# A two-phase encoder kernel on eight cores: 46 of the samples' 64 spectral tiles and their 18 second-step units moved into the main loop, one per main tile

## The chip, the cores and the metric

The kernel runs on 8 cores of one Trainium2 chip, the same program on each core, every core with its own batch elements (one prompt, two samples). There is no traffic between cores. The metric is the device time of the slowest core in microseconds. Of one execution there is a profile of the slowest core: TensorE (PE; PEld is its weight load), VectorE (DVE), ScalarE (ACT), GpSimd (POOL) and SyncE (SP, which here only issues DMAs).

## The reference, cut to what matters

```python
h = rmsnorm(x, g_norm)
z = h @ w_in                       # u_f, gate_f, q/k/v, gate_na, q_ca, gate_ca, three merge gates
y_f  = (fourier_mix(u_f) * silu(gate_f)) @ w_f_out     # Re(FFT2 over positions and the 96 channels of a group)
y_na = (neighborhood_attention(q, k, v, rpb) * silu(gate_na)) @ w_na_out
y_ca = (memory_attention(q_ca, mem k, mem v) * silu(gate_ca)) @ w_ca_out
merged = sigmoid(g0) * y_f + sigmoid(g1) * y_na + sigmoid(g2) * y_ca
x = x + merged @ w_out             # then the final rmsnorm
```

Per core there are one prompt of 8192 tokens and two samples of 4096, 1024 channels each, with 256 memory tokens per sequence. The Fourier branch mixes over all positions of a sequence, so it needs the whole sequence before its first output; the rest needs only neighbouring rows.

## The kernel before, in words

**The spectral phase** computes the Fourier mix as a two-step transform over the positions. A position is row r times 64 plus column c. A *spectral tile* takes one column c (128 rows: the prompt's, or both samples' 64 each) with all 1024 channels. `pe_T` multiplies it by the first DFT matrix `F1`, already scaled by the row norms (8 matmuls of 128x128, banks 0 to 3); VectorE evicts the result to `HS` (`dve_H`); `pe_proj` multiplies by `Wp`, the Fourier channels of w_in times the channel DFT (8 matmuls of 128x392); ScalarE evicts to `GS` (`act_d`), and `g_store` writes it to DRAM, `gd`. Tiles go in pairs v: SP loads a pair of x tiles (1 MB) into the four-deep ring `X2` (`x_load`), ScalarE squares (`act_square`), GpSimd adds eps and takes the power -0.5, VectorE casts (`dve_cast`) and scales `F1` (`dve_f1`). 67 pairs, 134 tiles: 0 to 63 the prompt, 64 to 69 the memory tokens (`pe_kv` makes keys and values, `km_store` stores them), 70 to 133 the samples.

**Second-step units.** A unit takes four of the first transform's frequencies over the 64 columns: loads from `gd` (`g_load`, into the ring `GC`), 16 matmuls of 64x196 against the table `Rt` (`pe_unit2`), and evictions to `YN` and, mirrored, `YM` (`evict_unit2`, half on ACT, half on DVE), which `y_store` writes to DRAM. The prompt has 17 units (J = 0 to 16), the samples 9 each (J = 17 to 34). The prompt's units run at tiles 78, 81, ... 126, one in every third (`TILE_OF`, L163). The samples' 18 run in the main part's four prologue steps (`PRO`, L165), after the table has been copied within SBUF (L745), for their layout uses other rows of it.

**Meanwhile** GpSimd loads `w_in` in 16 halves into `Win` (`pool_weights`, one every third pair), and six attention tables pass through `EBS` (load, exp on ACT, multiply on DVE), one in every fourth tile from 84 on.

**The main loop** runs over `OFFS`, i = -4 to 128, as a software pipeline: iteration i does the merge of tile i (six gate projections of 512 columns with six branch products, `pe_gate` and `pe_branch`), the queries, scores and gates of tile n = i + 1, the keys and values of tile f = i + 4, and the output product of tile i - 1. i = -4 to -1 are the prologue. There is no scheduler: each engine's order is written out by hand and held together by counted semaphores, so a wait stops everything behind it on that engine. Banks 4 to 7 (`BS`) take scores, keys, values and attention outputs in turn, bank 3 (`BX`) queries, small gates and the output product.

**SP's order in iteration i** (L1229 to L1258): transpose of `mrg` to `mT`; transpose of `xn` to `hT`; load of `xe`; transpose of `ab` to `abT` (which branch products 2 to 5 need); loads of `ybuf`, the spectral result of tile i + 2; load of `xl`, the residual row block of tile i; transpose of `fb` to `FT`. `xl` is a ring of two: `XL[i % 2]` is loaded in iteration i after the store of tile i - 2 from it has landed (L1251), is added to in iteration i + 1 and stored by GpSimd at the end of that iteration (L1183).

**PE's order in iteration i**: gate and branch 0, memory output, queries, gate and branch 1, first scores, gate 2, first half of the output product, branch 2, keys (`kp`), memory queries (`cp`), gate and branch 3, the other scores, gate and branch 4, second half of the output product, values and small gates, gate and branch 5, the rest.

Of the kernel before, what the change touches and what calls it, by code (L numbers as in the profile page):

```python
# [6 lines left out]
F32 = mybir.dt.float32  # L7
# [9 lines left out]
SCRATCH = 8192  # L17
BASE = 8320
# [9 lines left out]
def _consts():  # L28
# [21 lines left out]
    rt[:, :65, 1, 0], rt[:, :65, 1, 1] = np.sin(th), np.cos(th)  # L50
    order = list(range(0, 33, 2)) + list(range(1, 33, 2))
# [69 lines left out]
NPAIR, NTILE = 67, 134  # L121
# [13 lines left out]
def _mpos(J, i):  # L135
    return (2 - (J - 1) % 3) * 4 if i == 0 else (2 - J % 3) * 4 + 4 - i


def _mirrored(J, half):
    kind, b, j = UNITS[J]  # L140
    H = KINDS[kind]['H']
    out = []
    for kk in range(2):
        i = 2 * kk + half
        if i < len(_k1s(J)) and 0 < 4 * j + i < H - 1:
            out.append((kk, _mpos(J, i)))
    if len(out) == 2 and out[0][1] != out[1][1] + 2:
        return [out[:1], out[1:]]
    return [out] if out else []


def _has_mirror(J):
    return len(_k1s(J)) == 4


T_EV = [[1 + len(_mirrored(J, h)) if len(_k1s(J)) > h else 0 for h in range(2)] for J in range(len(UNITS))]
# [4 lines left out]
N_GC = [sum(1 + (len(_k1s(k)) > 1) for k in range(J + 1) if k % 2 == J % 2) for J in range(len(UNITS))]  # L161
N_YM = [sum(_has_mirror(k) for k in range(J) if k % 3 == J % 3) for J in range(len(UNITS))]
TILE_OF = {78 + 3 * J: J for J in range(17)}  # L163
TILE_OF_J = [78 + 3 * J for J in range(17)]
PRO = {-4: range(17, 22), -3: range(22, 27), -2: range(27, 31), -1: range(31, 35)}  # L165
NU = len(UNITS)
SEQ_LH = ((128, 65), (64, 33), (64, 33))
N_YB = [sum(4 if k < 64 else 8 for k in range(n + 1) if k % 2 == n % 2) for n in range(NT_ALL)]
GST = [sum(w % 3 == r for w in range(32)) for r in range(3)]
GST_ALL = [sum(w % 3 == r for w in range(64)) for r in range(3)]  # L170


def build_nc():
# [34 lines left out]
    with ExitStack() as es:  # L208
# [13 lines left out]
        o_L, o_T, o_M = 88064, 121856, 142336  # L222
        Win = [at('Win%d' % k, 11008 * k, [128, 5504], BF16) for k in range(8)]
        Wo = at('Wo', o_L, [128, 8, D], BF16)
        Wf = at('Wf', o_L + 17408, [128, 3, D], BF16)
        Wn = at('Wn', o_L + 23552, [128, 3, D], BF16)
        Wc = at('Wc', o_L + 29696, [128, 2, D], BF16)
# [14 lines left out]
        JK = ring('junk', [o_M + 40960, o_M + 75712], [128, D], BF16)  # L242
        F1S = ring('f1s', [o_M + 43008 + 256 * i for i in range(4)], [128, 128], BF16)
        HS = ring('hs', [o_M + 44032 + 2048 * i for i in range(2)], [128, 8, 128], BF16)
        Wp = at('Wp', o_M + 48128, [128, 8, 392], BF16)
        GS = ring('gs', [o_M + 54400 + 1568 * i for i in range(3)], [128, 2, 392], BF16)
        GC = ring('gc', [o_M + 59104 + 3136 * i for i in range(2)], [128, 2, 2, 392], BF16)
        YN = ring('yn', [o_M + 65376 + 1568 * i for i in range(2)], [128, 4, 196], BF16)
        YM = at('ym', o_M + 68512, [128, 12, 196], BF16)
        ident = at('ident', o_M + 73216, [128, 128], BF16)  # L250
        F1 = {k: at('f1_' + k, o_M + 73472 + 512 * i, [128, 128], F32) for i, k in enumerate('psm')}
        cs96 = at('cs96', o_M + 75008, [96, 98], BF16)
        Wf1 = at('Wf1', o_M + 59104, [128, 8, 384], BF16)
        WFT = ring('WfT', [o_M + 65376, o_M + 66400], [96, 4, 128], BF16)
        gn_t = at('gn_t', o_M + 75232, [128, 8], F32)
        gmm_t = at('gmm_t', o_M + 75264, [128, 8], F32)
        SA = ring('sa', [o_M + 75328 + 32 * i for i in range(4)], [128, 2], F32)
        SS = ring('ss', [o_M + o for o in (75232, 75264, 75296, 75488)], [128, 1], F32)
        SSF = ring('ssf', [o_M + 75520 + 32 * i for i in range(2)], [128, 1], F32)
        RDN = at('rdn', o_M + 75584, [128, 6], F32)  # L260
        RDC = at('rdc', o_M + 75616, [128, 6], F32)
# [25 lines left out]
        JF = at('jf', o_M + 71392, [128, D], BF16)  # L287
# [3 lines left out]
        mh = at('mh', o_M + 75648, [128, 2], F32)  # L291
        ep = at('ep', o_M + 75680, [128, 2], F32)
        THF = at('thf', o_M + 75712, [128, 384], F32)
# [13 lines left out]
        s_gc = [sem('g_loaded%d' % i) for i in range(2)]  # L307
        s_yn = [sem('y_natural_stored%d' % i) for i in range(2)]
# [13 lines left out]
        s_rc = sem('R_copied')  # L322
# [22 lines left out]
        TB = lambda J: (6, 7) if J < 17 or J % 2 == 0 else (0, 1)  # L345
# [57 lines left out]
        def pe_unit2(pe, J):  # L403
# [6 lines left out]
            if J == 17:  # L410
                pe.wait_ge(s_rc, 16)
                pe.wait_ge(a_ht, 2 * NTILE)
            pe.wait_ge(s_gc[J % 2], 16 * N_GC[J])
            done = J if J <= 17 else J - 1
            W(pe, t_ea, T_A[done])
            W(pe, t_ed, T_D[done])
            for kk in range(2):
                for s_ in range(2):
                    for ri in range(2):
                        for p in range(2):  # L420
                            i = 2 * kk + p
# [33 lines left out]
        def evict_unit2(en, which, J):  # L455
# [6 lines left out]
            W(en, s_yn[J % 2], 16 * (J // 2))  # L462
            src = bk[TB(J)[half]][:, 0:392].rearrange("p (k c) -> p k c", k=2)
            evict(en, which, YN[J % 2][:, half:half + 2 * n - 1:2, :], src[:, 0:n, :])
            W(en, s_ym[J % 3], 16 * N_YM[J])
            if half == 0 and J >= 1:
                W(en, s_ym[(J - 1) % 3], 16 * N_YM[J - 1])
            for run in _mirrored(J, half):
                i0, lo = run[0][0], run[-1][1]
                if len(run) == 2:  # L470
                    evict(en, which, YM[:, lo:lo + 3:2, :][:, ::-1, :], src)
                else:
                    evict(en, which, YM[:, lo, :], src[:, i0, :])

        def y_store(act, J):
            kind, bb, j = UNITS[J]
            n = len(_k1s(J))
            act.wait_ge(t_ea, T_A[J + 1])  # L480
            W(act, t_ed, T_D[J + 1])
            sq = 0 if kind == 'p' else 1 + bb
            act.dma_start(out=ynd[sq][:, 4 * j:4 * j + n, :], in_=YN[J % 2][:, 0:n, :]).then_inc(s_yn[J % 2], 16)
            if J >= 1 and _has_mirror(J - 1):
                H, Lq = KINDS[kind]['H'], KINDS[kind]['L'] // 4
                jm = j - 1
                t0 = 1 if 4 * jm + 4 == H - 1 else 0
# [843 lines left out]
```

## Time and profile before

| | |
|---|---|
| time, three runs | 4216.15, 4295.25 (median), 4347.66 us |
| the profiled execution | 4224.52 us, its span 4223.0 us (8 cores: 4204.4 to 4223.0 us) |
| PE busy | 3958.7 us, 94% (34880 matmuls) |
| DVE, ACT, POOL busy | 2548.6 us, 1880.5 us, 324.8 us |
| DMA | 456.59 MB, mean 108 GB/s |
| first second-step unit, last spectral product, first gate of the main loop | 285.7, 470.98, 594.93 us |

The span runs from the first to the last instruction of the slowest core. Rows are read as: line, engine, operation, output<-input by the program's names, count, then busy time and mean. An idle time is put down to what ended it. The granted clock is the share of TensorE's full speed (2.4 GHz) that was granted. The strips divide a stretch into 40 equal slices, each digit the busy share in tenths.

### The profile page before, as it was taken

The numbers are of one execution on the slowest core, as the hardware profiler recorded it, in microseconds if no ns is written. First come the engines' busy times: TensorE is split into PE (matmuls) and PEld (weight loads), VectorE is DVE, ScalarE is ACT, GpSimd is POOL, SyncE is SP. The second block draws the span as 40 slices with busy tenths as digits, with TensorE's granted clock in tenths as the row PEclk, the third lists the DMA queues.
The fourth block names the chain that finished last, engine by engine and source line by source line (L and its number), as shares of the span: only waits on it lengthen the run. The fifth ranks groups of instructions, "written<-read, shape, count | busy, mean of one in ns | idle before, by whom it ended". The sixth has DMA issues, their size and how long they took to land.

```text
span 4223.0 us, 102478 instructions; the slowest of 8 cores (4204.4 to 4223.0 us)
## 1 busy us (share of the span) xinstructions
PE 3958.7 (94%) x34880; PEld 2341.5 (55%) x34880; DVE 2548.6 (60%) x4653; ACT 1880.5 (45%) x3807; POOL 324.8 (8%) x560
## 2 busy tenths in 40 slices
PE   5666469999999999999999999999999999999998
PEld 3344345555555555555555555555555555555554
DVE  5667436566666666665666566666666665666665
ACT  4445334444444444444444444444444444444443
POOL 2222100000000000000000000000000000000000
PEclk9889779999999999999999999999999999999999
DMA  8999853343333334333333333334333433333332
GB/s 218 248 245 285 223 135 81 85 95 91 83 87 95 89 80 92 95 85 82 94 92 82 89 95 89 80 91 95 89 79 94 97 83 84 95 89 82 90 82 59
DMA packets 561365, 456.59 MB, mean 108 GB/s; under 512 B 460384, under 2 KB 497440, under 8 KB 552224
## 3 DMA queue, kind: packets, MB, share of 16 engines
q1 hardware_dynamic: 516096, 337.47, 34.1%
q0 software_dynamic: 25904, 86.86, 7.5%
q10 hardware_dynamic: 18864, 25.70, 1.7%
q8 instruction: 300, 4.92, 0.5%
q14 instruction: 201, 1.65, 0.1%
HBM read 274.34 MB, written 93.59 MB: 87 GB/s over the span
## 4 chain that ended last, share of the span: by engine, by line
PE 86%; DMA 9%; issue 2%; DVE 2%; ACT 1%; POOL 1%; SPq 1%; ACTq 0%; DVEq 0%; POOLq 0%
PE ps L766 46%; PE ps L772 11%; PE ps L793 10%; PE ps L821 10%; PE ps L803 3%; PE ps L933 3%; DMA gc<-gd_p 2%; DMA gd_p<-gs 2%; PE ps L383 1%; DMA rs<-c_rt 1%; DMA yn<-yn 1%; PE ps L845 1%; PE ps L816 1%; DMA ym<-ym 1%; DMA Wf<-w_in 1%
## 5 line engine op out<-in xcount | busy, mean ns | idle before, releaser
L766 PE MATMUL ps<-Win,hT 128*128 128x512 bf16 (+2 forms) x10240 | 2089.2, 353 | 5.6 <-DVE xl L1138 4.5
L766 PEld LDWEIGHTS ps<-Win,hT 128*128 128x128 bf16 x10240 | 953.9, 98 | 842.4 <-issue 33.5
L1053 DVE SCALAR_TENSOR_TENSOR tr<-tr,ps 128x512 f32<-128x512 f32 x512 | 351.9, 687 | 684.2 <-PE ps L793 510.9
L772 PE MATMUL ps<-hT,Win 128*128 128x128 bf16 x8192 | 505.2, 220 | 11.1 <-ACT yn L451 11.1
L772 PEld LDWEIGHTS ps<-hT,Win 128*128 128x128 bf16 x8192 | 475.5, 98 | 42.6 <-issue 12.6
L821 PE MATMUL ps<-Wo,mT 128*128 128x512 bf16 x2048 | 487.2, 381 | 6.7 <-DMA mT<-mrg 5.7
L952 ACT ACTIVATE tr<-ps 128x512 f32<-128x512 f32 x512 | 307.0, 600 | 152.1 <-PE ps L766 149.6
L952 ACT ACTIVATE ta<-ps 128x512 f32<-128x512 f32 x256 | 153.2, 599 | 444.4 <-PE ps L766 444.4
L821 PEld LDWEIGHTS ps<-Wo,mT 128*128 128x128 bf16 x2048 | 200.8, 98 | 251.3 <-issue 11.4
L1003 ACT ACTIVATE Pn<-ps 128x512 bf16<-128x512 f32 x512 | 260.0, 588 | 8.7 <-PE ps L803 8.7
L1053 DVE SCALAR_TENSOR_TENSOR ta<-ta,ps 128x512 f32<-128x512 f32 x256 | 174.7, 682 | 119.7 <-ACT ta L952 119.1
L1030 ACT ACTIVATE thf<-ps 128x384 f32<-128x384 f32 x128 | 62.9, 491 | 408.1 <-PE ps L766 408.1
L1075 DVE TENSOR_TENSOR Pn<-Pn,Tful 128x768 bf16<-128x768 bf16 x396 | 207.5, 553 | 60.7 <-ACT Pn L1021 43.7
L383 PE MATMUL ps<-Wp,hs 128*128 128x392 bf16 x1024 | 205.1, 346 | 37.8 <-DVE hs L572 27.5
L1008 ACT ACTIVATE kT<-ps 128x384 bf16<-128x384 f32 x128 | 62.9, 491 | 352.2 <-PE ps L772 350.5
L1062 DVE TENSOR_TENSOR mrg<-ta,tr 128x512 bf16<-128x512 f32 x256 | 177.2, 692 | 63.8 <-DVE tr L1053 63.8
L793 PE MATMUL ps<-Wn,abT 128*128 128x512 bf16 x768 | 207.5, 379 | 1.2 <-DMA abT<-ab 1.1
L793 PE MATMUL ps<-Wf,FT 128*128 128x512 bf16 x768 | 207.5, 379 | 0.9 <-DMA FT<-fb 0.9
L1178 POOL TENSOR_TENSOR ss<-ss,mh 128x1 f32<-128x1 f32 x124 | 69.3, 559 | 1764.0 <-DVE ss L1079 1764.0
L1058 DVE TENSOR_TENSOR ta<-ta,tr 128x512 f32<-128x512 f32 x256 | 177.2, 692 | 26.7
L1147 DVE SCALAR_TENSOR_TENSOR thf<-thf,ps 128x384 f32<-128x384 f32 x128 | 70.9, 554 | 173.9 <-ACT thf L1030 173.9
L572 DVE CAST hs<-ps 128x512 bf16<-128x512 f32 x256 | 163.9, 680 | 7.3 <-PE ps L373 7.3
(115 smaller groups left out, 4474.1 us busy)
## 6 DMA issues: line engine op xcount, KB each, us to landing
xl<-xp SPq DMA_DIRECT2D x66, 512.0 KB, 3.4
x<-xp SPq DMA_DIRECT2D x32, 1024.0 KB, 15.2
x<-xs SPq DMA_DIRECT2D x32, 1024.0 KB, 15.3
yp<-xl POOLq DMA_DIRECT2D x64, 512.0 KB, 3.5
xe<-xs SPq DMA_DIRECT2D x64, 512.0 KB, 3.7
xl<-xs SPq DMA_DIRECT2D x64, 512.0 KB, 3.9
ys<-xl POOLq DMA_DIRECT2D x64, 512.0 KB, 3.3
xe<-xp SPq DMA_DIRECT2D x61, 512.0 KB, 3.8
```

What stands on the lines that cost most here:

```text
L383: mm = pe.matmul(bk[4 + a % 2][:, 0:392], lhsT=HS[u % 2][:, k, :], rhs=Wp[:, k, :], start=(k == 0), stop=(k == 7))
L572: dve.tensor_copy(out=HS[u % 2][:, 4 * h:4 * h + 4, :], in_=src).then_inc(a_ht, 1)
L766: mm = pe.matmul(bk[bank][:, 0:n_], lhsT=h[:, k, :], rhs=Win[k][:, col:col + n_], start=(k == 0), stop=(k == 7))
L772: mm = pe.matmul(bk[bank][:, ch * 128:(ch + 1) * 128], lhsT=Win[k][:, col + ch * 128:col + (ch + 1) * 128], rhs=h[:, k, :], start=(k == 0) ...
L793: mm = pe.matmul(bk[BY], lhsT=a_[:, kc, :], rhs=w_[:, kc, half * 512:(half + 1) * 512], start=(kc == 0), stop=(kc == nkc - 1))
L821: mm = pe.matmul(bk[BX], lhsT=MTP[:, k, :], rhs=Wo[:, k, half * 512:(half + 1) * 512], start=(k == 0), stop=(k == 7))
L952: act.activation(out=dst, in_=bk[BG[u % 2]], func=AF.Tanh, scale=0.5).then_inc(m_t, 1)
L1003: act.activation(out=PN[:, par, 4 * ab:4 * ab + 4, :].rearrange("p u q -> p (u q)"), in_=bk[BS[par][ab]], func=AF.Exp, scale=0.125).then_i ...
L1053: dve.scalar_tensor_tensor(out=dst, in0=dst, scalar=1.0, in1=bk[BY], op0=ALU.add, op1=ALU.mult).then_inc(m_m, 1)
L1058: dve.tensor_tensor(out=TA[half], in0=TA[half], in1=TR[half], op=ALU.add).then_inc(m_a, 1)
L1062: dve.tensor_tensor(out=MG[:, half * 512:(half + 1) * 512], in0=TA[half], in1=TR[half], op=ALU.add).then_inc(m_a, 1)
L1075: dve.tensor_tensor(out=p4, in0=p4, in1=tab.rearrange("p (r h) j q -> p r h (j q)", r=2), op=ALU.mult).then_inc(m_p, 1)
```

## The change

It moves work, and computes the same. In particular:

- The spectral phase has 44 pairs (88 tiles) instead of 67: the prompt's 64, the memory's 6 and the samples' first 18. The prompt's units run at tiles 70 to 86, one per tile, through rings of three `GC`, three `YN` and three `YM`. The table loads through `EBS` come one per two tiles from 76 on; the `Win` loads are spread over 16 of the first 41 pairs; the loads of `gf_t` and `gn_b` come after the last tile. `Rt` is not copied.
- Main iterations i = 0 to 45 each do one sample tile q = i (`_c_tile`): SP loads x into `XL[i % 2]`, ahead of the residual's own load, once the store of tile i - 2 has landed; ACT squares; POOL adds eps and takes the power; DVE casts to `CX` and scales `CF`; PE does the first product into banks 4 and 7 after the memory queries; DVE evicts to `CH`; PE does the second product after gate 3 into bank 7; ACT copies to `CG`; SP stores.
- Main iterations i = 48 to 65 each do one sample unit (`_c_unit`): POOL loads the unit's own slice of a table from DRAM into `UR` (cast from f32), SP loads `UG`, PE does the 16 matmuls at the same place, ACT and DVE evict to `UY` and `UM`, SP stores.
- `THF` shares its buffer with `THN`, `JF` is replaced by `XN`; the branch weights are loaded after the prompt's last unit. Where the SBUF tiles lie is changed throughout.

The diff, cut to its core:

```diff
-NPAIR, NTILE = 67, 134
+NSP = 9
+NPAIR = 35 + NSP
+NTILE = 2 * NPAIR
+NCM = 64 - 2 * NSP
+UNIT_I0 = 48
...
-TILE_OF = {78 + 3 * J: J for J in range(17)}
-PRO = {-4: range(17, 22), -3: range(22, 27), -2: range(27, 31), -1: range(31, 35)}
+TILE_OF_J = [70 + J for J in range(17)]
+WIN_AT = {1 + (21 * j) // 8: j for j in range(16)}
...
+def _c_tile(i):
+    return i if 0 <= i < NCM else None
+def _c_unit(i):
+    return 17 + i - UNIT_I0 if UNIT_I0 <= i < UNIT_I0 + 18 else None
...
@@ pe_main
+                q, J = _c_tile(i), _c_unit(i)
+                if q is not None:
                     pe.wait_ge(m_e, e_a(n, 3))
+                    pe.wait_ge(c_cb, q + 1)
+                    pe.wait_ge(c_f1, q + 1)
+                    for h in range(2):
+                        for c in range(4):
+                            mm = pe.matmul(bk[BS[h][h]][:, c * 128:(c + 1) * 128], lhsT=CX[:, (4 * h + c) * 128:(4 * h + c + 1) * 128], rhs=CF, start=True, stop=True)
+                        mm.then_inc(c_T, 1)
+                if J is not None:
+                    pe.wait_ge(m_e, e_a(n, 3))
+                    pe.wait_ge(u_g, 16 * N_GCM[J])
+                    pe.wait_ge(u_r, 16 * (J - 16))
+                    pe_unit_s(pe, J)
+                pe_gate(pe, i, 3)
+                if q is not None:
+                    pe.wait_ge(c_ht, 2 * q + 2)
+                    for k in range(8):
+                        mm = pe.matmul(bk[BS[1][1]][:, 0:392], lhsT=CH[:, k, :], rhs=Wp[:, k, :], start=(k == 0), stop=(k == 7))
+                    mm.then_inc(c_pj, 1)
+                pe_branch(pe, i, 3)
                 if A:
                     pe.wait_ge(m_e, e_a(n, 3))
+                    if J is not None:
+                        pe.wait_ge(u_ea, U_A[J + 1])
+                        pe.wait_ge(u_ed, U_D[J + 1])
...
+                    if q is not None:
+                        pe.wait_ge(c_d, q + 1)
                     for hc in range(4):
                         mm = pe_mem_score(pe, hc)
@@ act_main, after the four exps and before tanh 2
+                if q is not None:
+                    act.wait_ge(c_x[q % 2], 16 * (q // 2 + 1))
+                    W(act, c_T, 2 * q)
+                    act.activation(out=CX, in_=XL[i % 2], func=AF.Square, scale=1.0 / 32, accum_out=CA[q % 2]).then_inc(c_sq, 1)
@@ act_main, after tanh 3
+                if q is not None:
+                    act.wait_ge(c_pj, q + 1)
+                    W(act, c_gs, 16 * q)
+                    act.activation(out=CG, in_=bk[BS[1][1]][:, 0:392], func=AF.Copy).then_inc(c_d, 1)
@@ dve_main
                 dve_unit(dve, i, 1)
+                if q is not None:
+                    dve.wait_ge(c_sq, q + 1)
+                    dve.tensor_copy(out=CX, in_=XL[i % 2]).then_inc(c_cb, 1)
                 dve_unit(dve, i, 2)
+                if q is not None:
+                    dve.wait_ge(c_rs, q + 1)
+                    W(dve, c_T, 2 * q)
+                    dve.tensor_scalar(out=CF, in0=F1['s'], scalar1=CA[q % 2], scalar2=None, op0=ALU.mult).then_inc(c_f1, 1)
...
+                if q is not None:
+                    W(dve, c_pj, q)
+                    for h in range(2):
+                        dve.wait_ge(c_T, 2 * q + h + 1)
+                        dve.tensor_copy(out=CH[:, 4 * h:4 * h + 4, :], in_=bk[BS[h][h]].rearrange("p (k t) -> p k t", k=4)).then_inc(c_ht, 1)
+                if J is not None:
+                    evict_unit_s(dve, 'd', J)
@@ pool_main
+                if J is not None:
+                    pool.wait_ge(c_pj, NCM)
+                    W(pool, u_pe, J - 17)
+                    j = UNITS[J][2]
+                    m = 2 if j < 8 else 1
+                    pool.dma_start(out=UR[:, 0:m].rearrange("p m r d k -> p (m r d k)"), in_=cst['rs'][:, 1024 * j:1024 * j + 512 * m]).then_inc(u_r, 16)
@@ sp_main, after the transpose of mrg and before that of xn
+                q, J = _c_tile(i), _c_unit(i)
+                if q is not None:
+                    W(sp, m_out[i % 2], 16 * (i // 2))
+                    sp.dma_start(out=XL[i % 2], in_=xs_c[:, 2 * NSP + q, :]).then_inc(c_x[q % 2], 16)
+                if J is not None:
+                    sp_unit_load(sp, J)
...
                 if 0 <= i < NT_ALL:
                     W(sp, m_out[i % 2], 16 * (i // 2))
+                    if q is not None:
+                        sp.wait_ge(c_cb, q + 1)
                     sp.dma_start(out=XL[i % 2], in_=rows_of([xp, xs[0], xs[1]], i)).then_inc(m_xl[i % 2], 16)
+                if q is not None:
+                    sp.wait_ge(c_d, q + 1)
+                    sp.dma_start(out=gd['s'][:, 2 * NSP + q, :], in_=CG).then_inc(c_gs, 16)
+                if J is not None:
+                    sp_unit_store(sp, J)
```

## Rows read from the trace of the kernel before

**Rows 1.** The page's head and its strip of the granted clock, 40 slices.

```profile
span 4223.0 us, 102478 instructions; the slowest of 8 cores (4204.4 to 4223.0 us)
...
PEclk9889779999999999999999999999999999999999
```

**Rows 2.** By stretch: us, PE, PEld, DVE, ACT, POOL, PEclk, DMA, GB/s.

```profile
266.00:476.00 210.00, 149.09 (x1245) 93.03 (x1242) 144.28 (x254) 112.09 (x226) 44.48 (x65) 0.91 0.93 264
476.00:595.00 119.00, 46.52 (x505) 35.80 (x506) 28.45 (x53) 28.53 (x67) 8.33 (x17) 0.63 0.75 175
595.00:4160.00 3565.00, 3557.09 (x31603) 2087.67 (x31600) 2191.83 (x4019) 1605.61 (x3248) 208.77 (x373) 1.00 0.37 88
```

**Rows 3.** DMA view, 280 to 440 us: queues; median us to landing.

```profile
q1 hardware_dynamic: 12069, 32.50, 72.0%
q10 hardware_dynamic: 7034, 9.81, 16.8%
q0 software_dynamic: 604, 2.43, 10.3%
...
gc<-gd_p SPq DMA_DIRECT2D x28, 196.0 KB, 14.5
```

**Rows 4.** Groups by line, 280 to 440 us: busy, mean ns | idle.

```profile
L572 DVE CAST hs<-ps 128x512 bf16<-128x512 f32 x90 | 57.6, 680 | 1.1 <-PE ps L373 1.1
L508 ACT ACTIVATE junk<-x 128x1024 bf16<-128x1024 f32 x44 | 46.3, 1053 | 7.9 <-issue 4.1 <-DMA x<-xs 2.2 <-DVE f1s L559 1.6
...
L553 DVE CAST xb<-x 128x2048 bf16<-128x2048 f32 x22 | 26.7, 1215 | 0.0
...
L453 DVE CAST yn<-ps 128x392 bf16<-128x392 f32 x15 | 8.4, 563 | 31.9 <-PE ps L430 31.9
```

**Rows 5.** Timeline of PE, 425 to 625 us: start us, us, line, op.

```profile
435.93 0.85 PE L430 MATMUL ps<-gc,Rt 64*128 64x196 bf16 x16
436.72 0.62 PE L373 MATMUL ps<-f1s,xb 128*128 128x128 bf16 x8
...
454.85 1.49 PE L383 MATMUL ps<-Wp,hs 128*128 128x392 bf16 x8 [0.51 <-DVE hs L572]
456.17 0.61 PE L373 MATMUL ps<-f1s,xb 128*128 128x128 bf16 x8
456.62 1.49 PE L383 MATMUL ps<-Wp,hs 128*128 128x392 bf16 x8
...
578.30 2.72 PE L772 MATMUL ps<-hT,Win 128*128 128x128 bf16 x24 [11.10 <-ACT yn L451]
...
594.93 1.89 PE L766 MATMUL ps<-Win,hT 128*128 128x512 bf16 x8
```

**Rows 6.** Chain of waits, 470 to 595 us, its shares by line.

```profile
by line: DMA yn<-yn 28.5%; DMA ym<-ym 22.3%; DMA Rt<-Rt 10.5%; SPq L1222 9.7%; issue 6.4%; DMA gc<-gd_s 3.6%; DMA FT<-fb 2.8%; PE ps L772 2.6%; PE ps L766 2.2%; ACTq L483 2.1%; ACT yn L451 1.8%; PE ps L430 1.2%; DVE xn L1084 1.0%; PE ps L80
```

**Rows 7.** Chain of waits in one main iteration: start, us, what.

```profile
1055.77 0.65 PE ps L793 x3
...
1058.65 1.51 PE ps L766 x7
```

**Rows 8.** Timeline of the same iteration: start us, us, engine, line, op.

```profile
1045.82 0.58 POOL L1183 DMA_DIRECT2D yp<-xl  x1 [3.18 <-DVE xl L1158]
...
1051.17 1.20 SPq L1247 DMA_TRANSPOSE abT<-ab  x1
...
1052.59 2.03 ACT L1003 ACTIVATE Pn<-ps 128x512 bf16<-128x512 f32 x4
...
1056.53 0.69 DVE L1053 SCALAR_TENSOR_TENSOR tr<-tr,ps 128x512 f32<-128x512 f32 x1 [4.21 <-PE ps L793]
```

**Rows 9.** DMA view, 1044.9 to 1056.9 us: slices of 0.3 us, landings.

```profile
DMA  0399984899857999439899500995033435938799
...
yp<-xl POOLq DMA_DIRECT2D x1, 512.0 KB, 3.2
...
abT<-ab SPq DMA_TRANSPOSE x1, 2.6
```

More of the change, by code:

```diff
@@ L132, in _k1s, with _mir_rows @@
     return list(range(4 * j, min(4 * j + 4, H)))
-def _mpos(J, i):
-    return (2 - (J - 1) % 3) * 4 if i == 0 else (2 - J % 3) * 4 + 4 - i
-def _mirrored(J, half):
+def _mir_rows(J):
     kind, b, j = UNITS[J]
[L141 to L156, printed above, removed]
+    return 0 if len(_k1s(J)) < 4 else (3 if j == 0 else 4)
+T_EV = [[(1 + (_mir_rows(J) > 0)) if len(_k1s(J)) > h else 0 for h in range(2)] for J in range(len(UNITS))]
+N_YS = [sum(J % 3 == r for J in range(17)) for r in range(3)]
+N_YMS = [sum(J % 3 == r for J in range(16)) for r in range(3)]
 T_A = [sum(T_EV[k][0] for k in range(J)) for J in range(len(UNITS) + 1)]
@@ L247, in build_nc @@
[L247 to L261, printed above, removed]
+        GS = ring('gs', [o_M + 48128 + 1568 * i for i in range(3)], [128, 2, 392], BF16)
@@ L817, in pe_mem_score, with pe_unit_s @@
             return mm
+        def pe_unit_s(pe, J):
+            n = len(_k1s(J))
+            for kk in range(2):
+                for s_ in range(2):
+                    for ri in range(2):
+                        for p in range(2):
+                            i = 2 * kk + p
+                            if i >= n:
+                                continue
+                            k1 = _k1s(J)[i]
+                            both = 0 < k1 < 32
+                            if s_ and not both:
+                                continue
+                            mm = pe.matmul(bk[BS[p][p]][:, kk * 196:kk * 196 + 196], lhsT=UR[64 * p:64 * p + 64, kk, 2 * ri + s_, :, :].rearrange("c d k -> c (d k)"), rhs=UG[64 * p:64 * p + 64, kk, s_, 196 * ri:196 * ri + 196], start=(s_ == 0 and ri == 0), stop=(ri == 1 and (s_ == 1 or not both)))
+            mm.then_inc(u_pe, 1)
         def pe_out(pe, i, half):
@@ L952, in act_tanh_unit, with evict_s, evict_unit_s @@
             act.activation(out=dst, in_=bk[BG[u % 2]], func=AF.Tanh, scale=0.5).then_inc(m_t, 1)
+        def evict_s(en, which, out, in_):
+            if which == 'a':
+                en.activation(out=out, in_=in_, func=AF.Copy).then_inc(u_ea, 1)
+            else:
+                en.tensor_copy(out=out, in_=in_).then_inc(u_ed, 1)
+        def evict_unit_s(en, which, J):
+            half = 'ad'.index(which)
+            n = (len(_k1s(J)) + 1 - half) // 2
+            if n == 0:
+                return
+            en.wait_ge(u_pe, J - 16)
+            W(en, u_yn, 16 * (J - 17))
+            src = bk[BS[half][half]][:, 0:392].rearrange("p (k c) -> p k c", k=2)
+            evict_s(en, which, UY[:, half:half + 2 * n - 1:2, :], src[:, 0:n, :])
+            if _mir_rows(J):
+                W(en, u_ym, 16 * sum(_mir_rows(k) > 0 for k in range(17, J)))
+                if _mir_rows(J) == 3 and half == 0:
+                    evict_s(en, which, UM[:, 1, :], src[:, 1, :])
+                else:
+                    evict_s(en, which, UM[:, 1 - half:4 - half:2, :][:, ::-1, :], src)
         def act_half(act, par):
```

280 lines of the change are left out of this document (157 added, 123 removed).

## The prediction

> **What bounds the kernel now.** I read the page first: its strips show two regimes [rows 1]. The granted clock is near full from the seventh slice on and before that falls to 0.8 and, in the fifth and sixth, to 0.7. The table by stretch says why [rows 2]. From 595 to 4160 us TensorE is busy 3557 of 3565 us at clock 1.00 and DMA 0.37: the main loop is bound by TensorE, and whatever it is given there costs its own length. From 266 to 476 us (the tiles after the memory tiles) DMA is 0.93 busy and TensorE only 149 of 210 us. In the next 119 us, where the prologue and 18 second-step units run, no compute engine is half busy.
>
> The spectral stretch in detail [rows 3]: between 280 and 440 us SP's queue fills 72.0% of 16 engines, and one unit's load takes 14.5 us from issue to landing. So this stretch is DMA-bound, and the three-deep rings see long latencies. The compute rows [rows 4] add up to much less. In the prologue, the chain of waits is mostly the landing of `yn` and `ym` stores, 28.5% and 22.3% of it [rows 6]: a ring of two output buffers, with a store between one unit and the next but one.
>
> The chain of waits in the main loop is matmuls only. I then placed, in one iteration, SP's queue and the DMA engines beside that chain [rows 7 to 9], because the change puts a wait into SP's queue there.
>
> **The change, step by step.** Base: main starts at 594.93 us [rows 5] and ends at 4223.0: 3628 us.
>
> *Spectral tiles.* 46 of 134 go. Each moved 0.524 MB of x on SP's queue and 0.1 MB of G on ACT's. SP's queue moved 32.50 MB in 72.0% of 160 us, 282 GB/s; ACT's 9.81 MB in 16.8%, 365 GB/s [rows 3]. That is 1.86 + 0.27 = 2.1 us of DMA time a tile, 98 us for 46. If DMA stays the limit the stage ends 98 us earlier.
>
> *Units one a tile.* The last 18 tiles hold 17 units, six table loads and the norm weights. DMA: 10 tiles of x not yet fetched (5.2 MB), units' loads 6.5 and tables 2.8 make 14.5 MB, 51 us; G and y stores 8.1 MB, 22 us; two Win halves at about 5 us each (the software queue gave 10.3% of 160 us, 16.5 us, to three of them and a mask) 10 us: 83 us, 4.6 us a tile. The load ring holds three: at 14.5 us a load and about 1.5 us of product and eviction, 5.3 us a tile. VectorE has 0.6 (half of L553), 0.28 for the scale, 1.36 (two L572), 1.1 (L453 twice) and 0.5 for a table: 3.9 us a tile [rows 4]. The rings and DMA are near each other; I take 5.1, 92 us, with 72 (VectorE alone) and 117 (6.5 a tile, loads slowed to 18 us) as bounds. Ahead of it, two Win halves come earlier (about 6 us) and SP now waits for the prompt's G stores before it stores the first memory keys (some 3 us): tile 70 starts at about 272 instead of 263, the stage ends at 364 (344 to 389) instead of about 476, where the stretch of [rows 2] ends.
>
> *Prologue.* The 18 units leave; the Rt copy too. What remains: gn_b and the fourth x tile are now loaded after the last tile, about 6 us; norm, pow and first transpose, 4 to 5 us; keys and values of three tiles on a slow clock, about 13 us; and the stretch from the last projection ahead of the first scores to the first gate, 594.93 − 578.30 = 16.6 us [rows 5]. Sum 41 us. The branch weights (issued after the last unit's products, about 17 us to land) lie under it; were that cover gone, they would add at most 5. The first gate comes at 405 (385 to 430) instead of 595.
>
> *Main loop, matmuls.* A tile's second product takes 456.17 − 454.85 = 1.32 us, its first 456.62 − 456.17 = 0.45, a unit 436.72 − 435.93 = 0.79 [rows 5]. 46 × 1.77 = 81 us, 18 × 0.79 = 14 us: 95 us, all on the path.
>
> *Main loop, ACT and VectorE.* The square (1.05 + 0.2) comes after the four exps, which end at 1054.6 in the iteration shown; tanh 2 follows it to 1056.5. VectorE waits for the square, casts (0.6), and does unit 2, which before too it could only start at 1056.53 after 4.21 us idle [rows 8]. The scale follows at about 1058.3; TensorE would ask for it when the key projections end, at 1058.65 [rows 7]. The evictions (1.4 us) lie under gate 3 (1.7 us), ACT's copy (0.5) under branch 3. I cost these at nothing; without that cover a late square would cost what it is late, up to 1 us a tile.
>
> *Main loop, SP's queue.* Here the change adds a wait. XL is taken for the sample's x, so SP stands until tile i−2's store has landed, ahead of the hT transpose, xe and the abT transpose. The store is issued at 1045.82 and lands 3.2 us later [rows 8, 9]: 1049.0. In the strip of the DMA engines (slices of 0.3 us) hT and xe move 1.4 us after their issue and for 1.4 us each, abT for 0.85, and abT has landed, at 1051.17 + 2.6 = 1053.8, 0.5 us after its data. So x moves from 1050.5 to 1051.9, then hT to 1053.3, xe to 1054.7, abT to 1055.55, landed at 1056.05. Branch 2 wants it at 1055.77 [rows 7]. So TensorE, which had 2.0 us of room, now stands about 0.3 us, and I take 0.5 with an uneven DMA: 46 × 0.5 = 23 us. From both sides: nothing if transfers overlap better than one after another, 1.3 us if each is 0.25 us slower, 60 us. Queued behind abT's wait on TensorE are branch 2, the key projections and everything after. In the 18 unit iterations the unit's two loads and POOL's table load (0.5 MB) come before abT instead: 0 to 0.8 us, taken 0.4: 7 us. SP's later waits (cast, G copy, unit evictions) stand ahead of FT's transpose only, which is issued 15 us later.
>
> In the strip [rows 9] the store, hT and xe follow each other with no empty slice, and abT after a gap of 0.6 us. The Trainium skill (DMA: Bandwidth & Descriptors, Queues, rings and completion order) says that each DMA engine consumes the descriptors of one ring in ring order; by that rule abT can't pass the inserted load and the 23 us stand; without it abT could land early, and the sum would be 23 us less. No row here tells the two apart.
>
> **Sum.** 405 + 3628 + 95 + 23 + 7 = 4158 us of span; the profiled run took 1.5 us more than its span, so 4160 against 4224.5, 1.5% less. The three runs shown have a median of 4295 and a lowest of 4216; the profile belongs to the lowest, and my figure too.
>
> **Rivals.**
> 1. *abT isn't late.* Everything above holds but TensorE never waits: 405 + 3628 + 95 = 4128, 2.3% faster. For it: 2.0 us of room now, and my estimate exceeds it by only 0.3. Against: four transfers of 5.05 us, 1.4 of start and 0.5 of landing in the 6.7 us from 1049.1 to 1055.77.
> 2. *The late transposes cost more and the crowded stage is slow.* 1.3 us in 46 tiles (60), 0.8 in 18 (14) and 25 us more before main: 4128 + 99 = 4227, no change. For it: the loads of 14.5 us in a full DMA, and SP waiting in order for three rings.
> 3. *Slower than before: the store's landing.* If in the main loop a store landed at 6.8 us or later instead of 3.2, SP would stand 3.6 us longer and abT would be 4 us late: 46 × 4 = 184 us, 4312, 2.1% slower. The point where it eats the gain is 2.1 us a tile (95/46). For it: in a full DMA a load takes 14.5 us [rows 3]; against: at that place the DMA engines are otherwise empty.
> 4. *The square as the wait:* if x lands over 1.5 us later than 1052.6, cast and scale come after 1058.65. 0.5 us a tile, 4181; it needs rival 2's slow DMA and goes with the forecast's side.
>
> **How the numbers follow.** Forecast (with 4) 0.42, rival 1 0.30, rival 2 0.20, rival 3 0.08. 2% (what a measurement of this kernel can tell from none) is 84 us: below 4140 is faster, above 4309 slower. Rival 1 with its stage bounds (−20, +25) is faster in some eight of ten, the forecast in three of ten: 0.24 + 0.12 = 0.36 faster. Slower 0.07, within 2% 0.57. Range: from rival 1 with the stage short (4128 − 23 = 4105) to 4280, which takes in rival 2 and the lower part of rival 3. Since cases of both signs hold chance, the forecast's own range is 4130 to 4195.
>
> **What would show it.** The first gate (line of the 512-wide projections) at 385 to 430 us. From there, iterations of about 28.1 + 1.8 us plus the wait while q runs, 28.9 plus in unit iterations, 28.1 elsewhere. In the list of waits, the branch product waiting for `abT<-ab`, 46 times about 0.5 us: right; none: rival 1; over 1 us: rival 2 or 3. The table of DMA landings: the store at 3.2 in main. TensorE waiting for the scaled f1 would be rival 4. Wrong would be: a first gate after 440, a granted clock under 1.00 in the main loop, or waits for the new G copy or unit evictions.

## The result, and the profile after

The changed kernel took 4326.7 us (median; 4315.1 to 4330.7 but for one disturbed run of 4636), against a kernel before that took 4216 to 4218 us when undisturbed: a ratio of 1.025 with a 95% interval of 1.0206 to 1.0295. It is slower. I had forecast 4160, with a range that ended at 4280. The profiled execution took 4315.1 us, 1.5 more than its span.

The page of the changed kernel: its head, its strips of PE's busy share and of the granted clock, and two of its groups.

```profile
span 4313.6 us, 102677 instructions; the slowest of 8 cores (4288.6 to 4313.6 us)
...
PE   5664999999999999999999999999999999999998
...
PEclk9887999999999999999999999999999999999999
...
L773 PE MATMUL ps<-hT,Win 128*128 128x128 bf16 x8192 | 526.6, 225 | 36.3 <-DMA hT<-xn 20.0
...
L794 PE MATMUL ps<-Wn,abT 128*128 128x512 bf16 x768 | 213.2, 387 | 119.0 <-DMA abT<-ab 119.0
```

The regime of the main loop now begins in the fifth slice: the granted clock is full from there, where before it was from the seventh [rows 1], as it should. The last row is the news: 119 us of idle TensorE in front of the branch product that needs `abT`. The row before it holds 36 us in front of the projections, nearly all in the prologue. The strip of tenths hides the 119 us: a digit 9 is 90% or more.

**Where main starts.** Timeline from 366 to 436 us (start us, us, engine, line, operation; the idle time before it in brackets):

```profile
369.96 1.49 PE L402 MATMUL ps<-Wp,hs 128*128 128x392 bf16 x8 [1.54 <-DVE hs L580]
...
385.48 1.34 SPq L1337 DMA_TRANSPOSE hT<-xn  x1
385.76 0.82 POOL L1251 DMA_DIRECT2D Wf<-w_f  x1
...
386.91 25.89 SPq L1337 DMA_TRANSPOSE hT<-xq  x3
...
388.08 0.91 POOL L1252 DMA_DIRECT2D Wo<-w_o  x1
...
391.42 2.72 PE L773 MATMUL ps<-hT,Win 128*128 128x128 bf16 x24 [19.97 <-DMA hT<-xn]
...
407.53 2.72 PE L773 MATMUL ps<-hT,Win 128*128 128x128 bf16 x24 [10.87 <-DMA hT<-xq]
...
435.05 1.24 PE L767 MATMUL ps<-Win,hT 128*128 128x512 bf16 x5
```

DMA view of 370 to 420 us, landings (KB each, median us from issue to landing):

```profile
Wo<-w_o POOLq DMA_DIRECT2D x1, 2048.0 KB, 27.9
...
Wc<-w_c POOLq DMA_DIRECT2D x1, 512.0 KB, 16.5
...
hT<-xq SPq DMA_TRANSPOSE x3, 20.4
...
hT<-xn SPq DMA_TRANSPOSE x1, 5.8
```

The spectral stage ends at 371.4 us, inside my 344 to 389. But the first gate comes at 435.05, not 405. The first transpose, issued 0.3 us ahead of the weight loads, lands in 5.8 us; the three behind them have a median of 20.4, and TensorE stands 10.87 and then 5.05 us more. The eight cores are not alike here: their first gates come between 420.0 and 435.1 us, that of the slowest core last.

**How long an iteration is.** The small product of line 862 comes once in each main iteration. Timeline of PE, its row in iterations 0, 46, 48, 66 and 126:

```profile
437.52 0.40 PE L862 MATMUL ps<-Vm,Pc 128*128 128x65 bf16 x8
...
1941.23 0.41 PE L862 MATMUL ps<-Vm,Pc 128*128 128x65 bf16 x8
...
1997.73 0.41 PE L862 MATMUL ps<-Vm,Pc 128*128 128x65 bf16 x8
...
2555.70 0.41 PE L862 MATMUL ps<-Vm,Pc 128*128 128x65 bf16 x8
...
4250.36 0.41 PE L862 MATMUL ps<-Vm,Pc 128*128 128x65 bf16 x8
```

So an iteration with a spectral tile takes (1941.23 − 437.52)/46 = 32.69 us, one with a unit 31.00, one with neither 28.24. Of the 4.45 us more, the matmuls were to be 1.77; 2.7 are lost, 123 us in all. Of a unit's 2.76, 0.79 were matmuls; 1.97 are lost, 35 us. What PE waited for, first over the tiles (438 to 1941 us), then over the units (1998 to 2556; us in total, times, longest):

```profile
PE ps L794 <- DMA abT<-ab: 91.1, 44, 3.5
PE ps L911 <- DVE cf L1193: 1.1, 1, 1.1
...
PE ps L794 <- DMA abT<-ab: 27.3, 16, 3.5
```

The wait holds 91.1/46 = 1.98 us of a tile's 2.7. The rest lies in the matmuls themselves. Over the tile iterations PE is busy 1408.9 us with 12290 matmuls here, and 1378.2 us with 12289 in u2 below, where it doesn't stand: 0.67 us a tile, for the same work. One iteration, with a stand somewhat longer than the mean, shows how. Chain of waits, 1000 to 1034 us:

```profile
1019.51 3.00 DMA yp<-xl
...
1022.59 0.33 SPq L1351
...
1023.07 1.22 SPq L1357
...
1024.39 0.86 SPq L1282
...
1025.45 6.32 DMA abT<-ab
...
1031.90 1.44 PE ps L794 x3
```

Its last piece as a row of the timeline, with the idle time before it:

```profile
1031.90 1.44 PE L794 MATMUL ps<-Wn,abT 128*128 128x512 bf16 x3 [2.65 <-DMA abT<-ab]
```

The table by stretch around it (us, PE, PEld, DVE, ACT, POOL, PEclk, DMA, GB/s):

```profile
1029.20:1031.80 2.60, 0.06 (x1) 0.00 (x0) 0.69 (x1) 0.42 (x1) 1.24 (x2) 0.92 0.36 59
1031.80:1034.00 2.20, 2.10 (x12) 1.30 (x13) 0.55 (x1) 0.00 (x0) 0.00 (x0) 0.50 0.74 240
1034.00:1036.50 2.50, 2.50 (x41) 2.50 (x40) 1.62 (x4) 0.51 (x2) 0.00 (x0) 0.84 0.01 3
1036.50:1040.00 3.50, 3.50 (x23) 1.86 (x21) 2.29 (x5) 2.02 (x5) 0.54 (x1) 1.00 0.00 0
```

The store lands after 3.0 us, then SP issues x, hT, xe and abT within 3 us, and abT lands 6.3 us after its issue. TensorE has stood 2.65 us by then, and it pays again: it goes on at half clock (0.50, the 1.2 GHz level). The 0.84 of the third row is a mean of both levels: read in slices of 0.4 us, the clock is 0.50 up to 1034.4, 0.52 in the next slice and 1.00 from 1034.8 on, so half clock lasted 3.0 us from the restart. The three branch products take 1.44 us there; the same group 26 us earlier, at full clock, took 0.81.

The same iteration's DMA view, 1018 to 1034 us (slices of 0.4 us; landings):

```profile
DMA  0029985898000295999999988995800083298983
...
yp<-xl POOLq DMA_DIRECT2D x1, 512.0 KB, 3.0
xl<-xs SPq DMA_DIRECT2D x1, 512.0 KB, 3.8
xe<-xp SPq DMA_DIRECT2D x1, 512.0 KB, 6.7
...
abT<-ab SPq DMA_TRANSPOSE x1, 6.3
```

I forecast a block of 5.05 us and a landing 0.5 us behind it. The block runs from 1023.5 to 1029.6, 6.1 us; then the engines are nearly empty for 1.2 us, there is one busy slice at 1030.8, and abT lands 2.2 us after the block. xe, issued 1.1 us ahead of abT, lands at 1031.1, behind the gap too. Over 35 iterations (600 to 1750 us) the median from issue to landing is 5.1 us for abT where the kernel before has 3.1, 5.2 for xe (3.7) and 4.3 for hT (3.2).

### The profile page after: what moved, and what is told of

The parts are those of the page before. It is cut to its first block, busy times and chain, and to the rows that moved or that the text cites. A ratio compares the mean times of both kernels' runs of the same rounds, so it can differ in the third digit from the quotient of the medians.

```text
span 4313.6 us, 102677 instructions; the slowest of 8 cores (4288.6 to 4313.6 us)
## 1 busy us (share of the span) xinstructions
PE 3981.8 (92%) x34880; PEld 2355.8 (55%) x34880; DVE 2551.4 (59%) x4676; ACT 1879.0 (44%) x3796; POOL 351.4 (8%) x624
## 4 chain that ended last, share of the span: by engine, by line
PE 71%; DMA 18%; DVE 4%; issue 3%; SPq 3%; ACT 1%; POOL 0%; DVEq 0%; ACTq 0%; POOLq 0%
PE ps L767 37%; PE ps L773 9%; PE ps L794 9%; DMA abT<-ab 8%; PE ps L838 7%; DMA yp<-xl 4%; DMA gd_p<-gs 2%; PE ps L804 2%; PE ps L975 2%; PE ps L922 1%; DVE xl L1235 1%; SPq L1357 1%; DMA rs<-c_rt 1%; DMA gc<-gd_p 1%; DMA vmd<-vmt 1%
## 5 line engine op out<-in xcount | busy, mean ns | idle before, releaser
L773 PE MATMUL ps<-hT,Win 128*128 128x128 bf16 x8192 | 526.6, 225 | 36.3 <-DMA hT<-xn 20.0
L773 PEld LDWEIGHTS ps<-hT,Win 128*128 128x128 bf16 x8192 | 496.9, 101 | 71.3 <-issue 43.6
L1099 ACT ACTIVATE thn<-ps 128x384 f32<-128x384 f32 x128 | 62.9, 491 | 405.9 <-PE ps L767 405.9
L794 PEld LDWEIGHTS ps<-Wn,abT 128*128 128x128 bf16 x768 | 71.0, 98 | 220.9 <-issue 151.4
L1272 POOL TENSOR_TENSOR ssf<-ssf,mh 128x1 f32<-128x1 f32 x128 | 69.5, 543 | 1303.8 <-DVE ssf L1231 1303.8
L1224 DVE SCALAR_TENSOR_TENSOR thn<-thn,ps 128x384 f32<-128x384 f32 x128 | 70.9, 554 | 171.8 <-ACT thn L1099 171.8
```

Of the source, the lines that this page charges most:

```text
L773: mm = pe.matmul(bk[bank][:, ch * 128:(ch + 1) * 128], lhsT=Win[k][:, col + ch * 128:col + (ch + 1) * 128], rhs=h[:, k, :], start=(k == 0) ...
L794: mm = pe.matmul(bk[BY], lhsT=a_[:, kc, :], rhs=w_[:, kc, half * 512:(half + 1) * 512], start=(kc == 0), stop=(kc == nkc - 1))
```

## The experiments

All were changed from the kernel after, and each is compared with the kernel before on the same chip. "Iteration" is the length over i = 0 to 45 read as above; without any loss it is 28.24 + 1.77 = 30.01 us.

**e1: the load behind abT.** SP's wait for the store and the load of x stand behind the abT transpose.

```diff
-                if q is not None:
-                    W(sp, m_out[i % 2], 16 * (i // 2))
-                    sp.dma_start(out=XL[i % 2], in_=xs_c[:, 2 * NSP + q, :]).then_inc(c_x[q % 2], 16)
...
                     sp.dma_start_transpose(out=ABT, in_=AB).then_inc(m_abt, 16)
+                if q is not None:
+                    W(sp, m_out[i % 2], 16 * (i // 2))
+                    sp.dma_start(out=XL[i % 2], in_=xs_c[:, 2 * NSP + q, :]).then_inc(c_x[q % 2], 16)
```

> The changed kernel with one step of SP's order moved: the wait for the store of tile i-2 and the load of the sample's x now stand behind the transpose of ab instead of ahead of the transpose of xn. Theory (order): the load's bytes and SP's wait ahead of xn, xe and ab make ab land late; then TensorE's 39 waits for abT (81 us in the 46 tile iterations) vanish and with them the fall of the granted clock after each; the x now lands some 3 us later, so the square, cast and scale come late and TensorE may stand up to 1 us at the first product. Iterations of 32.7 us become 30.0 to 31.2, the span 4313.6 becomes 4190 to 4245. Rival (plain contention: 0.5 MB more per iteration make every transfer slower, wherever they stand): the waits stay within 20% and the span stays at 4295 or more.

Ratio 1.0197 (1.0175 to 1.0219), iteration 32.27 us. abT lands in 3.0 us again, and what PE waits for has changed (428 to 1912 us):

```profile
PE ps L911 <- DVE cf L1193: 82.8, 46, 3.1
PE ps L794 <- DMA abT<-ab: 0.2, 1, 0.2
```

So the wait for abT comes from what stands ahead of it, SP's wait and the load together. But the place behind abT is no better: the iterations stay above the 30.0 to 31.2 expected, for there the square chain, which I had costed at nothing, has no cover, and each of 46 first products stands 1.8 us for the scaled `CF`.

**e2: the wait alone.** The load goes, SP's wait for the store stays; the kernel leaves out 46 tiles' input and works on what lies in the buffer.

```diff
                     W(sp, m_out[i % 2], 16 * (i // 2))
-                    sp.dma_start(out=XL[i % 2], in_=xs_c[:, 2 * NSP + q, :]).then_inc(c_x[q % 2], 16)
...
-                    act.wait_ge(c_x[q % 2], 16 * (q // 2 + 1))
```

> The changed kernel with SP's wait for the landing of tile i-2's store kept where it is, but the load of the sample's x left out (46 loads of 0.5 MB; the square and the cast read what lies in the buffer, so the samples' later Fourier tiles are not computed from x). Theory (bytes ahead of ab in the queue): without the load xn, xe and ab move 1.5 to 2 us earlier and abT's wait falls from 2.1 us to under 0.4: iterations of 30.0 to 30.5, span 4205 to 4235. Rival (the wait itself): hT and xe still start only after the store has landed, and abT's wait keeps at least 1.5 us: span 4280 or more.

Ratio 1.0037 (1.0021 to 1.0053), iteration 31.21 us, of it lost 1.2: between my theory (30.0 to 30.5) and the rival. PE's waits, 419 to 1855 us:

```profile
PE ps L794 <- DMA abT<-ab: 42.8, 36, 2.6
```

**f1: the load one iteration ahead, by GpSimd.** GpSimd loads x with a cast straight into `CX` behind its `ss` power of the iteration before, when `CX` is free; SP's wait and load and VectorE's cast go, and the square's unused output goes to `CH`.

```diff
+                if -1 <= i < NCM - 1:
...
+                    W(pool, c_T, 2 * i + 2)
+                    pool.dma_start(out=CX, in_=xs_c[:, 2 * NSP + i + 1, :]).then_inc(c_x[(i + 1) % 2], 16)
...
-                if q is not None:
-                    W(sp, m_out[i % 2], 16 * (i // 2))
-                    sp.dma_start(out=XL[i % 2], in_=xs_c[:, 2 * NSP + q, :]).then_inc(c_x[q % 2], 16)
```

> The changed kernel with the sample's x loaded by GpSimd's queue, cast to bf16 on the way, straight into CX, one iteration ahead (issued once the first product of the tile before is done, in the half of the iteration in which the DMA engines are empty). SP's wait and load and VectorE's cast are gone; the square writes into CH. Theory (the x load ahead of ab is the whole loss of the tile iterations): 46 iterations at 28.22 + 1.77 = 30.0 us instead of 32.7, so 124 us less: span 4190 (4180 to 4200), no waits for abT in them. Rival (the products themselves, or ACT and VectorE, cost more than their length in the loop): iterations stay above 31 us, span above 4235.

Ratio 1.0001 (0.996 to 1.0042), lowest time 4193.5. Iteration 30.05 us: nothing is lost. The waits, 428 to 1810 us:

```profile
PE ps L911 <- DVE cf L1190: 1.0, 1, 1.0
PE ps L794 <- DMA abT<-ab: 0.5, 2, 0.3
```

This settles the matmuls (30.05 − 28.24 = 1.81 for 1.77) and leaves ACT's, VectorE's and GpSimd's part at nothing, as forecast; VectorE's cast is not in this kernel. The unit iterations stay at 31.16 us.

**e6: the bytes without the wait.** As f1, but the cast load is issued in its own iteration, right behind the store, and SP doesn't stand. Its bytes don't lie quite where the load's bytes lay: it is issued 0.6 us behind the store and moves beside it, where the load of the changed kernel starts 3.1 us behind the store, when that has landed.

```diff
+                    W(pool, c_T, 2 * i)
+                    pool.dma_start(out=CX, in_=xs_c[:, 2 * NSP + i, :]).then_inc(c_x[i % 2], 16)
                     pool.wait_ge(c_sq, q + 1)
```

> The cast load by GpSimd (as in f1_cast_load_by_pool), but issued in the iteration that uses it, right behind the store of tile i-2, so that its 0.5 MB read moves in the same stretch as xn, xe and ab, with no wait on SP. In the kernel with SP's wait and no load the 46 iterations took 31.2 us, with both 32.7, with neither 30.05. Theory (both halves count on their own): the bytes alone make abT late by some 0.5 to 1 us: iterations of 30.5 to 31.3, waits for abT in at least half of them. Rival (the bytes only hurt because SP's wait has pushed everything behind them): iterations at 30.05 to 30.3, hardly a wait for abT.

Ratio 1.0031 (1.0017 to 1.0045), iteration 30.59 us: 0.6 lost. PE's waits, 431 to 1839 us:

```profile
PE ps L794 <- DMA abT<-ab: 19.8, 21, 2.3
```

Waits for abT came in 21 iterations, just under the half expected. So these bytes, some 2.5 us earlier than the load's, cost 0.6 us a tile. That is less than they cost in their old place, as e7 shows.

**e7: the same load on another queue.** GpSimd waits for the store and then issues the plain load of x; SP never stands. hT and xe are now issued ahead of the load, abT 1.2 us behind it (iteration at 1004 us).

```diff
                 if q is not None:
+                    W(pool, m_out[i % 2], 16 * (i // 2))
+                    pool.dma_start(out=XL[i % 2], in_=xs_c[:, 2 * NSP + q, :]).then_inc(c_x[q % 2], 16)
                     pool.wait_ge(c_sq, q + 1)
...
-                if q is not None:
-                    W(sp, m_out[i % 2], 16 * (i // 2))
-                    sp.dma_start(out=XL[i % 2], in_=xs_c[:, 2 * NSP + q, :]).then_inc(c_x[q % 2], 16)
```

> The changed kernel with the wait for the store of tile i-2 and the plain f32 load of the sample's x moved from SP's queue to GpSimd's, right behind that store: the same bytes into the same buffer as early as the store allows, but SP no longer stands and xn, xe and ab are issued as in the kernel before. Theory (SP standing is the larger part, and bytes in another queue hurt less): waits for abT under 30 us in all, iterations of 30.3 to 31.0 instead of 32.7, span 4215 to 4250. Rival (the DMA engines' capacity in that stretch is the limit, whichever queue issues): iterations of 32 us or more, span above 4280.

Ratio 1.0245 (1.0215 to 1.0275). My theory missed. On the slowest core, whose mean clock was 0.970, the iteration took 32.69 us; on core 0, at 0.980, 31.92, where core 0 of the changed kernel takes 32.44. There PE waits 58.2 us for abT instead of 83.2, and 4.7 instead of 1.1 for the scaled `CF`. The landings on the slowest core, 600 to 1750 us:

```profile
xl<-xs POOLq DMA_DIRECT2D x35, 512.0 KB, 5.9
...
abT<-ab SPq DMA_TRANSPOSE x35, 5.8
```

Core by core against the changed kernel, 1.9 of 2.4 us lost a tile stay on core 0 and 2.2 of 2.5 in the mean of the eight: some four fifths or more, although SP is never behind. (On cores 2 and 3, at a clock of 0.97, the iterations are as long as in the changed kernel.) Half a megabyte that starts when the store has landed falls on the transposes, whichever queue issues it.

**u1 and u2: the units.** u1 is f1 with SP's two unit loads behind the abT transpose; u2 is f1 with GpSimd's load of `UR` one iteration ahead, behind both powers.

```diff
-                if J is not None:
-                    sp_unit_load(sp, J)
...
                     sp.dma_start_transpose(out=ABT, in_=AB).then_inc(m_abt, 16)
+                if J is not None:
+                    sp_unit_load(sp, J)
```

> f1_cast_load_by_pool with SP's two loads of a sample unit (0.4 MB in 784-byte pieces) moved behind the transpose of ab. The 18 unit iterations take 31.1 us where the 16 matmuls of a unit account for 28.25 + 0.79 = 29.04. Theory A (these loads are what makes abT late there): iterations of 29.1 to 29.8, span 25 to 36 us less than f1's. Theory B (GpSimd's load of the table, 0.5 MB read and cast, is): they stay above 30.4.

```diff
+                J = _c_unit(i + 1)
                 if J is not None:
...
-                if 4 <= f + 1 < NT_ALL:
-                    pool.wait_ge(m_ep, f + 2)
```

> f1_cast_load_by_pool with GpSimd's load of a unit's table moved one iteration ahead, behind the power for the norm, so that it moves in the empty half of the iteration. Theory B (this load makes abT late in the unit iterations): iterations of 29.1 to 29.8 instead of 31.1. Theory A (SP's own two loads do): they stay above 30.4. If both give about half, the two loads add up.

Neither gave an interval (lowest times 4211.7 and 4159.8), so the iterations decide. A unit iteration takes 31.16 us in f1, 29.96 in u1, 29.27 in u2; the matmuls alone would make it 29.03. The table load is the dearer of the two; the savings, 1.2 and 1.9, add up to more than the 2.1 that there were, so taking either away also shortens what the other costs. In u2, 1872 to 2399 us:

```profile
PE ps L794 <- DMA abT<-ab: 2.1, 4, 0.7
```

**e4: the weights after the transposes.** GpSimd waits for the four prologue transposes before the branch weights' loads.

```diff
+            for f in range(4):
+                pool.wait_ge(m_hp[f], 16)
             for w_, d_, n_ in ((Wf, w_f, 3), (Wn, w_n, 3), (Wc, w_c, 2)):
```

> The changed kernel with one wait more on GpSimd: the four weight loads (4 MB in SBUF) are issued only when the four prologue transposes hT have landed. Theory (the software queue's loads hold up the transposes behind them: hT landed 20 us after issue): the transposes land within 4 us each, keys and values follow, first gate at 405 to 415 instead of 435, span 20 to 30 us less (4285 to 4294). Rival (the weights are needed as soon as they are there): the first branch product then waits for Wf, the first gate stays at 430 or later and the span within 8 us of 4313.6.

Ratio 1.0221 (1.0205 to 1.0237). The product of line 862 of iteration 0 comes at 414.5 us on this run's slowest core, for 437.5 on that of the changed kernel. These are two different cores; in the mean of the eight it comes at 411.4 for 430.8, 19 us earlier, and the span falls by 15 (the slowest core's by 10.1), less than the 20 to 30 expected. The slowest core's waits, 371 to 440 us:

```profile
PE ps L773 <- DMA hT<-xn: 19.7, 1, 19.7
PE ps L794 <- DMA FT<-fb: 7.6, 1, 7.6
```

The 15.9 us for `xq` are gone; 7.6 come back at the first `FT`, which now meets the weights.

**f2: f1, u1, u2 and e4 together.**

> All loads out of the way: the sample's x by GpSimd one iteration ahead, SP's unit loads behind the transpose of ab, GpSimd's table load one iteration ahead, and the four weight loads behind the prologue's transposes. Theory (the change's loss lies in these four places and nowhere else): 46 iterations at 30.05, 18 at 29.05 to 29.3, the first gate at 412 to 418, so the end at 415 + 1382 + 527 + 28.25 x 63 + some 20 of the end = 4125 (4115 to 4140), faster than the kernel before by 1.6 to 2.2% . Rival (once one late transfer is gone the next one appears, of FT or hT): iterations above by 0.5 us or more, span 4160 or more.

Ratio 0.9839 (0.9821 to 0.9856), four runs of 4144.5 to 4146.4 us: 1.6% less time than before and 4% less than after. Line 862 in iterations 0, 46, 48 and 66:

```profile
418.36 0.54 PE L862 MATMUL ps<-Vm,Pc 128*128 128x65 bf16 x6
...
1801.71 0.41 PE L862 MATMUL ps<-Vm,Pc 128*128 128x65 bf16 x8
...
1858.21 0.41 PE L862 MATMUL ps<-Vm,Pc 128*128 128x65 bf16 x8
...
2382.90 0.41 PE L862 MATMUL ps<-Vm,Pc 128*128 128x65 bf16 x8
```

An iteration takes 30.07 us with a tile and 29.15 with a unit. Its span of 4143.6 missed my 4125 by 19 us, and most of that is a slip in my sum. The first product of line 862 came 3 us later than the 415 taken. The tiles and units together took 1908 us for the 1909 expected. The iterations beside them and the end took 1817 us, as in the kernel before, and I had put down 1800. What is left to gain is the first `FT`, for which TensorE stood 7.8 us here as in e4.

**f3: `Wo` after the first `FT`.** f2 with the 2 MB load of `Wo` held back until then.

```diff
-            pool.dma_start(out=Wo, in_=w_o.rearrange("(k p) n -> p k n", p=128)).then_inc(s_wo, 16)
             for i in OFFS:
                 f = i + 4
+                if i == 0:
+                    pool.wait_ge(m_ft, 16)
+                    pool.dma_start(out=Wo, in_=w_o.rearrange("(k p) n -> p k n", p=128)).then_inc(s_wo, 16)
```

> f2_all_moved with the last weight load (Wo, 2 MB in SBUF) held back until the first FT transpose of the main loop has landed; in f2 that transpose took 10.8 us from issue to landing behind the weight loads and the first branch product waited 7.8 us for it. Theory (a transpose issued beside GpSimd's large loads is always late): FT lands in 3 us, the first branch product at about 409 instead of 417, Wo still in time for its first use some 35 us later: span 4136 (4128 to 4141), ratio to the kernel before 0.981 to 0.984. Rival (it waits for Wf, Wn and Wc as much as for Wo): less than 3 us gained.

Ratio 0.9858 (0.983 to 0.9887), lowest 4150.1: no gain. The wait for `FT` fell to 2.3 us, and the next transpose, the first `abT`, took its place. Landings between 405 and 450 us:

```profile
Wo<-w_o POOLq DMA_DIRECT2D x1, 2048.0 KB, 17.3
...
abT<-ab SPq DMA_TRANSPOSE x1, 14.1
```

TensorE stood 8.4 us for it. This transpose was issued 2.4 us behind the 2 MB load and landed 0.9 us ahead of it. The load would have to lie where no transpose follows, or be cut in pieces; neither was tried.

## Why the prediction was wrong

Against my 4158 us of span stand 4313.6. The first gate makes +30, the tiles 123 − 23 = +100, the units 35 − 7 = +28; the remaining −2 is the rest.

- *Spectral tiles, units one a tile:* right. 364 forecast, 371.4 measured: the samples' first tile at 274.4 for 272, the 18 tiles in 97 us for 92. The DMA-bound stage gave its time back.
- *Prologue:* missed. Of the branch weights I wrote that they "lie under it" and would add at most 5 us without cover. I looked for who waits for the weights and not for what is issued behind them: the three `xq` transposes stood behind 4 MB. From the last product to the first gate it took 64 us for 41. Keeping the weights away (e4) brings the first gate to 395.7 to 406.5 us on the eight cores, where 405 was forecast; 8 us of that come back as the wait for the first `FT`.
- *Matmuls:* right, 1.81 us a tile in f1 for 1.77; unit iterations of 29.15 for 29.03 in f2. They were sized at full clock; what the stands take from it is counted under SP's queue.
- *ACT and VectorE:* right in the place that the change gave them (one wait, 1.1 us). Rival 4 became real only in e1, which moved the load: the cover was 1.8 us too short there.
- *SP's queue:* this is the step that failed. The mechanism was the forecast one, a wait of the branch product for `abT<-ab` in 44 of 46 iterations. Its size was not: 1.98 us instead of 0.5, and outside my bound of 1.3. I laid the four transfers end to end at the durations of [rows 9] and let abT land 0.5 us behind its data. Measured in the iteration shown: the block 1 us longer, and 1.7 us more from the end of the block to the landing. Over 35 iterations abT takes 5.1 us from issue to landing, where the row I went by has 2.6 [rows 9]. The bound was worked out of the same strip, one in which nothing collided. On top comes a term that I didn't have: what TensorE loses in clock behind the stands, 2.7 − 1.98 = 0.7 us a tile, 32 us in all; I had named a clock under 1.00 as a sign of being wrong, and it was 0.98.
- *Units:* the same step, 1.97 us for 0.4. The greater part goes with GpSimd's table load (u2), which I had only counted with SP's two.
- *Rivals:* 1 fell: TensorE waits. Rival 2 had the right kind, late transposes that cost more and a late first gate, but its sizes were too small: 1.3 us a tile for 2.7, 0.8 a unit for 1.97, 25 us ahead of main for 30. Rival 3 named 4312 us, but by a store that lands at 6.8 us; the median in main was 3.2. The time came out as rival 3's by chance, the cause did not.

For the ring order I had quoted (the Trainium skill, DMA: Bandwidth & Descriptors, Queues, rings and completion order) e7 is the nearest test: with the load on another queue, abT still came late. The ring is thus at most the smaller part of it, some 0.5 of 2.4 us on core 0. The same section says that a DMA's semaphore increment lands only after every earlier write of that DMA engine, across its queues. The landings agree: 5.8 us for abT behind a load of GpSimd's in e7, 14.1 behind `Wo` in f3, where it landed just ahead of the whole load. No run tells this apart from plain sharing of the engines' time.

What stays open: why abT lands 2.2 us behind the busy block, with 1.2 us of nearly empty engines between. It was not tried with fewer descriptors or a smaller transpose. How the loss divides between SP's wait and the bytes is open too: the wait alone costs 1.2 us a tile (e2), the bytes alone 0.6 when they move early (e6) and 2.2 when they start at the store's landing (e7), both together 2.5 in the mean of the cores. So the parts don't add up to the whole, and what the bytes cost depends on where they start. The share that isn't waiting differs too: 0.7 us a tile in after, 0.3 in e2, where each stand was 1.2 us on average.

## What to carry to other kernels

Before a transfer or a wait is put ahead of a transpose that TensorE needs, take the room that the transpose has (2.0 us here) and treat it as spent by one half-megabyte transfer, on whichever queue; then ask of each new DMA which transposes are issued behind it, not only who waits for it. Load what is known early one iteration ahead, in a stretch without transposes (in f2 some 11 us behind abT's issue and 10 us ahead of FT's), here through GpSimd with the cast in the load, which also freed VectorE of it. A stand of TensorE can cost its own length and then some at half clock, so a wait that returns in every iteration costs more than its own sum in the list.

## What the runs showed of the hardware beyond that

- A stand of 2.65 us in an otherwise full loop was followed by 3.0 us at a granted clock of 0.50 and then by 1.00; over the 46 tile iterations the mean was 0.98, and 1.00 in f2, which has the same 46 with hardly a stand.
- SP's transposes land late behind GpSimd's loads: 3.0 us in f2's main loop, 5.8 in e7, 14.1 behind `Wo` in f3, 20.4 (median of three) behind four weight loads in the prologue of after.
- The same half megabyte of x, with cast, issued far from the transposes costs TensorE nothing: 0.3 us of waits for abT in all of f2's 46 tiles.
